# Expert stages whose ends are combined tile by tile into the next projections

**Profile.** One profiled execution on the slowest core, in us unless ns is written; L12 is line 12 of the kernel. 1 busy time (PEld: TensorE's weight loads), 2 busy tenths in 40 slices (PEclk: granted clock), 3 DMA queues, 4 the chain that ended last, 5 costly groups with the idle time before them and its releaser, 6 DMA issues. The chain is left out here.

```text
span 3188.2 us, 34231 instructions
## 1 busy us (share of the span) xinstructions
PE 2901.0 (91%) x13990; PEld 1724.4 (54%) x13990; DVE 1054.8 (33%) x2733; ACT 563.2 (18%) x1264; POOL 200.5 (6%) x367
## 2 busy tenths in 40 slices
PE   7999999999999999999999799999829997888884
PEld 4576547854576647865576554444414564333331
DVE  3443423413443524523464321212141253111112
ACT  2232311101222312102252100000000231000000
POOL 0000130000000000000000000000020010000001
PEclk9999999999999999999999899999959998999997
DMA  6257446344256437441300399999953115999995
GB/s 225 81 191 252 152 149 233 116 146 158 81 192 239 161 116 272 154 153 61 125 28 36 157 414 429 425 426 428 419 173 114 71 54 235 427 425 429 426 427 234
DMA packets 183269, 720.05 MB, mean 226 GB/s; under 512 B 16032, under 2 KB 25216, under 8 KB 158016
## 3 DMA queue, kind: packets, MB, share of 16 engines
q1 hardware_dynamic: 163600, 667.51, 53.5%
q0 software_dynamic: 19216, 50.24, 4.9%
q10 hardware_dynamic: 288, 0.01, 0.0%
HBM read 694.02 MB, written 25.53 MB: 226 GB/s over the span
## 5 line engine op out<-in xcount | busy, mean ns | idle before, releaser
L2355 PE MATMUL bank<-wslot,xgT 128*64 128x512 f32 x1040 | 479.9, 617 | 81.4 <-DMA wslot<-in_moe_w_up 70.7
L2356 PE MATMUL bank<-wslot,xgT 128*64 128x512 f32 x1040 | 480.7, 618 | 0.0
L538 PE MATMUL bank<-h1T,wslot 128*128 128x256 f32 x2176 | 479.0, 382 | 0.0
L538 PEld LDWEIGHTS bank<-h1T,wslot 128*128 128x128 f32 x2176 | 415.1, 192 | 58.5 <-issue 2.0
L2355 PEld LDWEIGHTS bank<-wslot,xgT 128*64 128x64 f32 x1040 | 142.3, 142 | 357.0 <-issue 357.0
L2372 DVE TENSOR_TENSOR hid<-gs,bank 64x512 f32<-64x512 f32 x65 | 67.7, 1042 | 521.4 <-ACT gs L2366 521.4
L2410 PE MATMUL bank<-wslot,aT 128*64 128x512 f32 x1040 | 230.4, 595 | 1.5 <-DVE aT L612 1.5
L2330 PEld LDWEIGHTS bank<-sel,hT 128*128 128x128 f32 x1600 | 185.8, 196 | 39.9 <-issue 25.2
L2330 PE MATMUL bank<-sel,hT 128*128 128x128 f32 x1600 | 192.0, 281 | 14.5 <-DVE sel L2309 14.5
L2356 PEld LDWEIGHTS bank<-wslot,xgT 128*64 128x64 f32 x1040 | 142.3, 142 | 16.6 <-issue 16.6
L2410 PEld LDWEIGHTS bank<-wslot,aT 128*64 128x64 f32 x1040 | 72.7, 137 | 135.3 <-issue 131.8
(11 more groups left out here) (374 smaller groups left out, 3477.7 us busy)
## 6 DMA issues: line engine op xcount, KB each, us to landing
wslot<-in_moe_w_gate SPq DMA_DIRECT2D x65, 2048.0 KB, 16.8
wslot<-in_moe_w_up SPq DMA_DIRECT2D x65, 2048.0 KB, 12.4
wslot<-in_moe_w_down SPq DMA_DIRECT2D x65, 2048.0 KB, 13.6
wslot<-in_w_in SPq DMA_DIRECT2D x36, 2048.0 KB, 8.9
wslot<-in_w_ada SPq DMA_DIRECT2D x24, 2048.0 KB, 8.2
wslot<-in_ffn_w_up SPq DMA_DIRECT2D x20, 2048.0 KB, 9.3
y_rows<-yo POOLq DMA_DIRECT2D x130, 128.0 KB, 7.7
wslot<-in_w_proj_ssd SPq DMA_DIRECT2D x8, 2048.0 KB, 9.4
```

The lines of the kernel that those rows point to most:

```text
L538: ins = pe.matmul(b.t[:, 0:width], w[:, k, j * P:(j + 1) * P], xT(k), start=(k == 0), stop=(k == kc - 1))
L2355: pe.matmul(bk.t[other, :], xt.t[:, k, mine], wg[:, k, :], start=(k == 0), stop=(k == KD - 1))
L2356: ins = pe.matmul(bk.t[mine, :], xt.t[:, k, mine], wu[:, k, :], start=(k == 0), stop=(k == KD - 1))
```

**Old kernel.**

| what | value |
|---|---|
| time, median of 3 runs (lowest to highest) | 3188.62 us (3188.59 to 3191.61) |
| the profiled execution: time, span | 3190.29 us, 3188.2 us |
| TensorE busy, mean granted clock | 2901.0 us (91%), 0.96 |
| VectorE, ScalarE, GpSimd busy | 1054.8, 563.2, 200.5 us |
| DMA | 720.05 MB, mean 226 GB/s |
| layer 0, TensorE: last expert matmul ends, first projection of layer 1 begins | 2305.4 us, 2377.1 us |
| layer 1, TensorE: last expert matmul ends | 3147.5 us |
| VectorE steps for one token tile after its rows have landed | 0.75, 1.28, 1.23 and 1.23 us |
| gather of a tile's rows at the end: issue, and from there to landing | 1.0 us, 5.8 us |
| the wait of all engines and the branch between the last store of rows and the next transfer | 15.9 us in layer 0, 7.4 us in layer 1 |
| table load of ScalarE ahead of the first square root after each expert stage | 1.28 us |

**Task.**

```python
for l in range(DEPTH):
    # sh1, sc1, g1, sh2, sc2, g2 come from the conditioning vector, one set for x, one for the context
    h_l = modulate(x_lat, norm_mix[l], sh1, sc1)      # rmsnorm(x, g) * (1 + scale) + shift
    h_c = modulate(x_ctx, norm_mix[l], sh1c, sc1c)
    o_c, o_l = mixer(h_c, h_l, ...)                   # layer 1: neighbourhood attention, o_l alone
    x_lat = x_lat + g1 * o_l
    h_l = modulate(x_lat, norm_ffn[l], sh2, sc2)
    if not last:
        ...
        y = hier_moe(concatenate([h_c, h_l]), ...)    # sum over 2 experts of w * (silu(x Wg) * (x Wu)) Wd
        x_ctx = x_ctx + g2c * y[:n_c]
        x_lat = x_lat + g2 * y[n_c:]
    else:
        x_lat = x_lat + g2 * hier_moe(h_l, ...)
return rmsnorm(x_lat, norm_final)
```

**Modification.**

- The gate rows are fetched before the experts of a layer begin, into a buffer that lives longer; the unused rows of `y_rows` are filled early in the kernel.
- The engines no longer wait for everything ahead of the branch: they wait for the count of further blocks, and the gathers alone wait for the stored rows. The square root table is loaded behind the branch.
- Rows are gathered for tiles 2 and 3 first, then 0 and 1. The first weight goes on with ScalarE, the rest on VectorE as before.
- In layer 0 a tile that is combined is normed at once: a diagonal matrix of the inverse roots goes through TensorE with x, so that the product is scaled and transposed. The query projections take tiles 2 and 3 as each is ready; tiles 0 and 1 are finished between them, and `na` tile 2 is the first that reads all four.
- `na` weight tiles 2, 3 and 4 are issued once the rows of tiles 2 and 3 have landed.
- The zeroing of the query buffer moves from VectorE to GpSimd, and the fetches of the attention bias come behind the query projections.
- In layer 1 the final row is fetched early, the norm is done tile by tile in one VectorE pass each, and each tile is stored by its own transfer.

The diff, cut to its core; removed lines that the listing above shows are left out:

```diff
         return i, view, self.landings[i]
 
     def give(self, i, mark):
-        self.issue(i + len(self.slots), mark)
+        j = i + len(self.slots)
+        if self.held is not None and j >= self.held:
+            self.kept.append((j, mark))
+        else:
+            self.issue(j, mark)
+
+    def hold(self, key):
+
+        self.held = next((j for j, (k, _) in enumerate(self.plan) if k == key), None)
+
+    def let_go(self, *deps):
+
+        self.held = None
+        for j, mark in self.kept:
+            self.issue(j, mark, *deps)
+        self.kept = []
...
             b.free = [use(j, b.t[:, 0:width], mark)]
 
+    def root_ready(self):
+
+        zero, root = self.early[:, 3 * KD:3 * KD + 1], self.early[:, 3 * KD + 1:3 * KD + 2]
+
+        @self.block.scalar
+        def _(act):
+            for due in self.due(act, (self.act, self.act.count)):
+                act.wait_ge(*due)
+            self.act.mark(act.activation(root, zero, ACT.Sqrt).then_inc(self.act.sem, 1))
...
 SPAN_R = 2 * (SEQ // GRID_W) - 1
 
+def expert_rows(K):
+
+    K.y_dram = []
+    for l in range(2):
+        nb, first = blocks_of(l)[1], EXPERTS + ALWAYS[l]
+        K.y_dram.append(K.nc.dram_tensor(f"y_rows{l}", [nb * CAP, D], F32).ap())
+
+        @K.block.gpsimd
+        def _(g):
+            K.move(g, K.y_dram[l][first * CAP:, :].rearrange("(b p) d -> p b d", p=CAP),
+                   K.const[0:CAP, 0:D].unsqueeze(1).broadcast_to([CAP, nb - first, D]))
...
+def neighbourhood_attention(K, hT, hready, oT, spare, late, fetch_gate):
...
     with ExitStack() as ctx:
         w = work_buffers(K, ctx, 0, 0)
-        bias = K.turn(ctx, "bias", 2, [P, 4, TT, SEQ])
+        bias = Turn([Buf(late[:, 2 * D * i:2 * D * (i + 1)].rearrange("p (h t s) -> p h t s", h=4, t=TT)) for i in range(2)])
         qT = K.sb("qnT", [P, HC, SEQ], ctx=ctx)
-        blank = K.blanked(qT[:, :, :])
+
+        @block.gpsimd
+        def _(g):
+            for due in K.due(g, *K.settled):
+                g.wait_ge(*due)
+            K.mb = K.pool.mark(g.memset(qT[:, :, :], 0.0).then_inc(K.pool.sem, 1))
+        blank = K.mb
         kT = K.sb("knT", [P, HC // 2, NT2 * P], ctx=ctx)
         vn = K.sb("vn", [P, NT2, HC * HD2], ctx=ctx)
...
                     K.mv = K.dve.mark(v.tensor_tensor(b.t[:, i, :, :], b.t[:, i, :, :], K.c("window"), ALU.add)
                                       .then_inc(K.dve.sem, 1))
             fetched[n] = b, [K.mv]
-        fetch(0)
-        fetch(1)
-
         def turned(dst, n, query):
             def use(i, bank, mk):
                 b = tok.next()
                 return c
             return use
         for n in range(2):
-            K.tokens_out([("na", n)], lambda k, t: hT[:, k, (t + 2) * P:(t + 3) * P], TT, hdeps, turned(qT, n, True))
+            K.tokens_later(("na", n), lambda k, t: hT[:, k, (t + 2) * P:(t + 3) * P], TT, [], turned(qT, n, True),
+                           lambda t: hready(n, t))
+        hdeps = hready(2, 0)
+        K.noted()
+        fetch(0)
+        fetch(1)
         for n in range(2):
             add_window(n)
             K.tokens_out([("na", 2 + n)], lambda k, t: hT[:, k, t * P:(t + 1) * P], NT2, hdeps, turned(kT, n, False))
...
+def further_blocks(K, l, nb, xid, ready, slots, h_rows, y_dram, bufs, spare):
 
     nx, first = nb - EXPERTS, EXPERTS + ALWAYS[l]
     used = xid[0:1, nx:nx + 1]
+    kept = [(b, b.free) for b in [*K.banks.bufs, *(b for t in bufs.values() for b in t.bufs)]]
+
+    @K.block.tensor
+    def _(pe):
+        for due in K.due(pe, ready):
+            pe.wait_ge(*due)
+
+    @K.block.scalar
+    def _(act):
+        for due in K.due(act, ready):
+            act.wait_ge(*due)
+
+    @K.block.gpsimd
+    def _(g):
+        for due in K.due(g, ready):
+            g.wait_ge(*due)
+
+    @K.block.sync
+    def _(sp):
+        for due in K.due(sp, ready):
+            sp.wait_ge(*due)
     with ExitStack() as ctx:
+        X = K.apart(ctx, f"further{l}", 1, [spare])
         X.plan_experts(l, range(first, nb))
         K.end()
         n = K.nc.values_load(used, min_val=0, max_val=nx)
         with K.nc.If(n > ALWAYS[l]):
             X.begin()
             X.start_weights()
+            free = {name: Turn([t.bufs[t.n % len(t.bufs)]]) for name, t in bufs.items()}
+            run_experts(X, free, l, range(first, nb), slots, h_rows, y_dram)
             X.settle()
             X.end()
         K.begin()
+    for b, marks in kept:
+        b.free = marks
 
 class Experts:
...
+        else:
+            late, dif, incl = like.kept
+            self.kept = late[:, 0:T, :], dif[:, 0:T], incl
         self.marks = {}
-        first = EXPERTS + ALWAYS[l]
-
-        @K.block.gpsimd
-        def _(g):
-            K.move(g, self.y_dram[first * CAP:, :].rearrange("(b p) d -> p b d", p=CAP),
-                   K.const[0:CAP, 0:D].unsqueeze(1).broadcast_to([CAP, self.nb - first, D]))
-
     def x_of(self, t):
         return self.streams[t // 2][0][:, t % 2, :] if len(self.streams) == 2 else self.streams[0][0][:, t, :]
...
+    def run(self, rows, gate):
+
         K, l = self.K, self.l
+        self.yg, self.gate, self.gm = Turn([Buf(rows[:, D * i:D * (i + 1)]) for i in range(4)]), gate, []
+
+        @K.block.gpsimd
+        def _(g):
+            for _, s in self.streams:
+                self.gm.append(K.move(g, gate[:, s, :], self.modrows[l, MG2, s].partition_broadcast(P), *K.settled))
         with ExitStack() as ctx:
+            bufs = expert_buffers(K, ctx, self.tiles)
+            self.stored = run_experts(K, bufs, l, range(EXPERTS + ALWAYS[l]), self.slots, self.h_rows, self.y_dram,
+                                      lambda: self.weigh(ctx))
+            further_blocks(K, l, self.nb, self.xid, K.xid_ready, self.slots, self.h_rows, self.y_dram, bufs, rows)
+        K.root_ready()
+        K.noted()
+        self.order = [2, 3, 0, 1][:self.tiles] if self.tiles > 2 else [0, 1]
+        self.ys, self.scaled, self.blended, self.behind = {}, {}, {}, list(self.order)
+        for _ in range(2):
+            self.gather()
+
+    def gather(self):
+
+        if not self.behind:
+            return
+        K, t = self.K, self.behind.pop(0)
+        self.ys[t] = []
+        for k in range(2):
+            y = self.yg.next()
 
             @K.block.gpsimd
             def _(g):
+                sig = K.moved.next()
+                for due in K.due(g, (sig, sig.count) if sig.count else None, *y.free, *self.stored):
+                    g.wait_ge(*due)
+                self.ys[t].append((y, sig.mark(g.indirect_dma_start(
+                    y.t, None, self.y_dram[0:self.nb * CAP, :],
+                    bass.IndirectOffsetOnAxis(ap=self.yrow[:, 2 * t + k:2 * t + k + 1], axis=0)).then_inc(sig.sem, 16), 16)))
+
+    def scale(self, t):
+
+        K, wts = self.K, self.wts
+        y0, m0 = self.ys[t][0]
+
+        @K.block.scalar
+        def _(act):
+            for due in K.due(act, m0, K.mw):
+                act.wait_ge(*due)
+            self.scaled[t] = K.act.mark(act.activation(y0.t, y0.t, ACT.Copy, scale=wts[:, t, 0:1]).then_inc(K.act.sem, 1))
+
+    def blend(self, t):
+
+        K, wts = self.K, self.wts
+        (y0, _), (y1, m1) = self.ys[t]
+
+        @K.block.vector
+        def _(v):
+            for due in K.due(v, self.scaled[t], m1):
+                v.wait_ge(*due)
+            self.blended[t] = K.dve.mark(v.scalar_tensor_tensor(out=y0.t, in0=y1.t, scalar=wts[:, t, 1:2], in1=y0.t,
+                                                                op0=ALU.mult, op1=ALU.add).then_inc(K.dve.sem, 1))
+        y1.free = [self.blended[t]]
+
+    def finish(self, t):
+
+        K, xt = self.K, self.x_of(t)
+        (y0, _), (y1, _) = self.ys[t]
+
+        @K.block.vector
+        def _(v):
+            for due in K.due(v, self.blended[t], *self.gm):
+                v.wait_ge(*due)
+            for due in K.due(v, K.dve.mark(v.tensor_tensor(y0.t, y0.t, self.gate[:, self.s_of(t), :], ALU.mult).then_inc(K.dve.sem, 1))):
+                v.wait_ge(*due)
+            K.mv = K.dve.mark(v.tensor_tensor(xt, xt, y0.t, ALU.add).then_inc(K.dve.sem, 1))
+        y0.free = [K.mv]
+        return K.mv, y1
...
+def last_norm(K, x, M, row_src, ctx, out):
+
+    row, stat = K.sb("row", [P, D], ctx=ctx), K.turn(ctx, "stat", 2, [P, 4])
+
+    @K.block.gpsimd
+    def _(g):
+        K.ms = K.move(g, row[:, :], row_src.partition_broadcast(P), *K.settled)
+    rm = K.ms
+    yield
+    stored, normed = [], {}
+    for t in range(TT):
+        M.scale(t)
+    for t in range(TT):
+        M.blend(t)
+        mark, junk = M.finish(t)
+        normed[t] = K.root_mean((Turn([junk]), stat), x[:, t, :], D, mark)
+    for t in range(TT):
+        xt, (st, m) = x[:, t, :], normed[t]
+
+        @K.block.vector
+        def _(v):
+            for due in K.due(v, m, rm):
+                v.wait_ge(*due)
```

(114 more changed lines are left out.)

156 lines of the change are left out of this document (36 added, 120 removed).

**After the run.** New time over old: 0.9891, so faster.

The changed kernel takes 3153.24 us, median of 4 runs (3149.62 to 3159.07), against 3190.11 us before (3188.59 to 3201.97). The ratio is 0.9891, with a 95% interval from 0.9874 to 0.9907. It is faster, by 36.9 us by the medians; 45.6 were forecast, and 3153 lies within the range. The profiled execution took 3150.68 us with a span of 3148.9 us, 39.3 less than before.

The account below looks back on a forecast made before the run. The change was taken to act in two gaps where TensorE idles and no weight transfer sets the pace: 3188.6 - 36.5 (layer 0) - 9 (end) = 3143 us, between 3130 and 3160, chance of faster 0.94.

Parts of the forecast that it names:

- 36.5 us for layer 0: Gap behind layer 0's experts: first projection 43 us earlier, less about 6.5 us for tiles 0 and 1, net 36.5 us.
- The end of the kernel: Behind layer 1's experts: earlier gathers, table load and final-row fetch off the chain, one VectorE pass, halved last transfer: 9 us.
- What bounds the stages: Both gaps idle; projections bound by TensorE, experts by transfers; the ring refills between, so earlier starts end equally earlier.
- The branch: Layer 0, last rows issued to gathers: about 6 us instead of 15.9, with three weight tiles held and no all-engine wait.
- the step that failed most: Layer 0's query projections: tiles 0 and 1 finished underneath, transposes and evictions costing TensorE about 6.5 us before the third weight tile.
- The ways to the other side: Risks in layer 0: TensorE's clock staying low, or gathers queueing behind weights; chance of slower 0.04.
- The half level: TensorE's clock kept at half through 115 us of projections by short pauses: up to 115 us more, about 3258 us.
- The milder failure: Layer 0: gathers of tiles 0 and 1 queue behind 6 MB of released weights (15 us), giving back 10 us.

**Why the prediction held in sign and range and missed two of its terms.**

**The outcome.** The change shortens two chains of single steps during which neither TensorE nor the weight transfers work. From the last expert matmul of layer 0 to the third weight tile of the next projections it is 79.6 us instead of 103.5, and from the last expert matmul of layer 1 to the end of the kernel 30.3 instead of 40.7. These 34.3 us are most of the 39.3 between the two profiled spans, and without the rest the kernel would still have come within the stated range. The forecast had 36.5 us for layer 0 and 9 us for the end: the first was 12.6 us too high, the second 1.4 too low. Of the other 5.0, 3.1 were there when layer 0's experts began, and 1.9 lie in attention and experts of layer 1; both are of the size by which such stages differ from run to run (over all profiled runs the first line lay between 2296.8 and 2307.6 us, and the other between 733.6 and 740.4 us).

**The main cause, by parts.** The kernel is faster mainly because the next projections of layer 0 start 32.6 us behind the last expert matmul instead of 71.7. The stretch of query projections behind that start is 15.2 us longer and gives so much of the 39.1 back. The end of the kernel adds 10.4 us. In layer 0 no single part carries the 23.9 us that are left. With all four tiles finished ahead of the first projection the third weight tile began at 83.8 us instead of 79.6, so overlapping projections with tiles 0 and 1 is worth 4.2 as it was built. With most pauses of the overlapped projections taken away it began at 70.9, 12.9 us ahead of the kernel without overlap. With the norms, in addition, put behind the combining of all tiles it began at 92.2: norming each tile beside the combining of the next is worth another 8.4, the largest part that a run of its own shows. That single run also had one more end of block ahead of the experts, and its gathers began at 12.8 us instead of 14.5; without this head start the order would by estimate be worth about 10. The remaining 11.3 us, from 92.2 to 103.5, belong to what these two kernels kept: earlier gathers, held weights and a shorter chain for each tile. Two runs price parts of that, each taken away from the full change: with the wait of all engines put back, the third weight tile came 6.7 us later, and with no weight tile held 7.9 us. Of these, 5.2 and 4.8 us arose ahead of the first projection; nearly all the rest is query projections that ran at a low clock in the one run and not in the other. They are not to be added to the others, since the parts feed one another.

**What bounds the stages: right.** The prediction said that both ends of experts are idle gaps and that what begins earlier ends earlier by as much, because the ring of weights is full again in between. From the third weight tile to the last expert matmul of layer 1 it took 738.6 us before and 736.7 after. The gain of layer 0 passed through to the end.

**The end of the kernel: right in sum, not in each term.** 9 us were expected and 10.4 came. The gathers begin 1.8 us earlier instead of the 3 expected; the chain of VectorE and ScalarE shrank by 6.4 us, after the first weight went to ScalarE, the norm became one pass, and the table load and the fetch of the final row left the chain. The last store and its landing took 1.9 us less. No run takes these parts apart. The table load took 1.28 us before and after. The Trainium skill, "ScalarE: Activation LUTs", section "What ACT_TABLE_LOAD costs", gives about 1283 ns for the load, and the trace agrees.

**The branch: mis-sized.** The prediction priced the stretch from the last store of rows to the gathers at about 6 us where 15.9 had stood, taking the wait for the rows and the weights in flight to be what filled it. It measured 12.2 us. A drain of GpSimd at the end of the block, for which every engine waits, fills most of it: 9.8 us behind layer 0, and 3.0 us more for the branch behind it; 4.3 us of drain behind layer 1. The drain behind layer 0 took 10.1 us with five weight tiles issued and 9.7 us with none, 9.1 us when all rows had landed before it began and the DMA engines were idle, and 8.1 us when an added end of block had left only 67 transfers since the last drain. The rows under way add some 0.8 us; neither the weights, nor the rows, nor the count of transfers accounts for the rest, and what does stays open. Removing the wait ahead of it could not bring what was expected: with the wait put back, the gathers came 4.0 us later. The gathers began at 14.5 us after the last matmul instead of the 8.6 that the prediction implies; the chain behind them took 18.1 us instead of 20, so the first projection came at 32.6 us against 28.6.

**The query projections: the step that failed most.** Tiles 0 and 1 were to cost TensorE 6.5 us. The stretch grew from 31.8 to 47.0 us, by 15.2. Three tiles are turned in it (1.95 + 3.03 + 1.95 us), as tile 3 was left out of the sum, and four pauses come to 8.7 us. The longest stands before the first query tile is turned back: its copy is placed behind ScalarE's squares for tiles 0 and 1, although its bank was ready long before. Two others are waits of the second weight tile's projections for tiles they do not read, right behind the turning of those tiles on TensorE. The fourth is the wait for tile 3, which is read. The time at a low clock, about 3.3 us, stands in place of 1.6 us that the first projections lost to it before (15.50 us for 32 matmuls, 13.90 for the next 32). With the copy placed ahead and the two waits gone, both in one run, the stretch took 37.9 us and the kernel 3136.40 us (ratio to the kernel before 0.9841, interval 0.9817 to 0.9864). That each engine takes its work in the order given is also what the Trainium skill states for ScalarE and VectorE ("Perfetto Trace Analysis", section "Tensor Engine Instruction (MATMUL, LD_WEIGHTS)", which calls them strict first in, first out); the trace agrees, with 2.55 us of TensorE spent on it.

**The ways to the other side.** Of full speed, TensorE's clock was granted 0.62 in the gap, 0.92 over the interleaved projections and 1.00 behind them. The half level came back for short spells only, which cost about 3.3 us (one projection of 8.80 us instead of 7.11, one turning of 3.03 instead of 1.95, one turning back of 1.11 instead of 0.60), and nothing near 115 us was lost. The milder failure, gathers of tiles 0 and 1 queueing behind the released weights for 10 us, did not come either: they were issued at 2328 to 2334 us, and ScalarE could begin on them at 2336.28 and 2340.38. The first took 8.3 us from issue to use, against 4.7 for the first gather of tile 2, but VectorE came to its rows only at 2345.45, so the delay was hidden.

**What to carry to other kernels.**

When work is interleaved to fill a gap, list for each engine the order in which its queue now holds the pieces, and look for a small copy behind a long chain and for waits on data that the instruction does not read: here the pauses cost 8.7 us, twice the 4.2 that starting early had brought. Before a wait is removed, look at what stands right behind it in the queue; if that is long in itself and starts no sooner than the last issue, it still stands between the work and what was to start early. And add up the parts that were moved, not only those that were kept: the tile that was turned later is still turned on the same engine.

**What the runs showed of the hardware.**

The end of a block costs a drain of GpSimd that the busy times of the profile do not count, between 0.54 and 10.1 us in these kernels. It was 8.1 to 10.1 us behind layer 0's experts and 3.2 to 4.3 us behind layer 1's in all kernels, for a reason that these runs narrow down but do not give. With all rows landed before it, as before the change and with the wait put back, it took 8.80 and 9.05 us in layer 0 and 3.25 and 3.17 in layer 1; with rows still under way and three weight tiles held, 9.83 and 4.29.

Issuing a gather from GpSimd took 0.93 to 1.01 us in most cases. Of the four behind its 3.52 us fill of the query buffer, with VectorE and ScalarE at work, the first two took 1.74 and 1.65 us:

```profile
2321.54 3.52 POOL L2238 MEMSET qnT<- 128x4096 f32 x1
2327.95 1.74 POOL L2865 DMA_INDIRECT late<-y_rows,yrow  x1 [2.88 <-DVE x L2904]
2329.99 1.65 POOL L2865 DMA_INDIRECT late<-y_rows,yrow  x1 [0.30 <-issue]
2332.36 0.93 POOL L2865 DMA_INDIRECT late<-y_rows,yrow  x1 [0.72 <-DVE x L2904]
```

The same two values come back where all four tiles precede the projections. Where the norms came behind the combining, the first took 1.74 us again and the second 0.95. No run here took the cause apart.
